# Values as plain products, a new order of the projections, the position transform ahead of attention, head outputs kept on chip

## What was changed

- Values are computed token-major as plain products (8 token tiles of 128 by blocks of 512 value columns, 16 matmuls each) on the same forms of h, and stored so that attention loads them without transposing. Each block sums halves of its weights on VectorE first.
- The projections run in a new order: ten query and key units of panel 0, then of panel 1, then the other own units alternating between the two panels, values of 1 and 0, then panels 2 and 3. The sums of squares are matmuls by a matrix of ones instead of additions on GpSimd; VectorE makes all forms of h; panel 0's x stays on chip between its two passes. ScalarE issues the stores, GpSimd only weight loads. Six PSUM banks serve the products.
- The position and channel transform is computed between the projections and attention; its operands are loaded during the last value blocks, and its result stays on chip.
- In attention, scores run one key tile further ahead, the squares move from ScalarE to GpSimd, the sum of squares shares the bank of the softmax sums, and head outputs are written into the tile that the merge reads. Five merge weight tiles are loaded during attention.
- The general waits between stages are replaced by single ones on most engines. x is laid out in DRAM by panel.

```diff
+    pair = [(2 * i, 2 * i + 1) for i in range(12)] + [(2 * i, 2 * i + 1) for i in range(18, 34)]
+    qk, gate, keys = pair[:12], pair[12:], pair[6:12]
+    order = []
+
+    def alone(P, ms):
+        order.append(('f', P, None))
+        order.extend(('u', P, m) for m in ms)
+
+    def values(P):
+        order.extend(('v', P, b) for b in range(3))
+
+    alone(0, qk[:10])
+    w1 = (1, len(order))
+    alone(1, qk[:10])
+    begins = len(order)
+    for m in qk[10:] + gate:
+        order.extend([('u', 0, m), ('u', 1, m)])
+    ws = (begins, len(order))
+    values(1)
+    begin2 = len(order)
+    values(0)
+    w2 = (begin2, len(order))
+    order.append(('f', 2, None))
+    values(2)
+    order.extend(('u', 2, m) for m in keys)
+    w3 = (w2[1], len(order))
+    alone(3, keys[:3])
+    values(3)
+    order.extend(('u', 3, m) for m in keys[3:])
...
+    first = [(0, s) for s in range(17)]
+    for x in range(24):
+        first.append((0, 17 + x))
+        if x < 16:
+            first.append((1, x))
+    for (lo, hi), steps in ((w1, [(1, s) for s in range(16, 41)]),
+                            (ws, [(3, s) for s in range(17)] + [(2, s) for s in range(17)]),
+                            (w2, [(2, s) for s in range(17, 41)]),
+                            (w3, [(3, s) for s in range(17, 41)])):
+        slots = [(i, s) for i in range(lo, hi) for s in range({'u': 4, 'v': 8, 'f': 0}[order[i][0]])]
+        for x, step in enumerate(steps):
+            at_slot.setdefault(slots[x * len(slots) // len(steps)], []).append(step)
...
+    x0 = [nc.alloc_sbuf_tensor_at(f"b_x0{k}", [128, 1024], F32, offset=BASE + 4 * K1 * k) for k in range(14)]
+    x0 = [t[:] for t in x0] + [rpb[:, 0, :], rpb[:, 1, :]]
...
-                    e.matmul(pb[use % 8][:], lhsT=onesb[:], rhs=acc[P % 2][:, j * 512:(j + 1) * 512], start=True, stop=True).then_inc(*r_mm.mark(P, j))
+                    ins = e.matmul(pb[6 + j][:], lhsT=onesb[:], rhs=sqb[s % 2][:, j * 512:(j + 1) * 512], start=s == 0, stop=s == 15, skip_group_check=True)
+                ins.then_inc(*sq_sum.mark(P, s))
...
+            if u['kind'] == 'v':
+                H = hop[HOP[P]]
+                for t in range(8):
+                    sl = slice(t % 4 * 128, t % 4 * 128 + 128)
+                    use = u['bank'][t]
+                    if use >= 6:
+                        w.wait_ge(*bank_free(use - 6))
+                    for k in range(16):
+                        c = (0 if k < 8 else 4) if t < 4 else (3 if k < 8 else 1)
+                        w.wait_ge(*formed.when(P, k % 8, c))
+                        if c in (0, 1):
+                            ci = u['comb'] + k % 8 // 2
+                            w.wait_ge(*combined.when(ci))
+                            rhs = cview(ci % 7)[:, k % 2, :]
+                        else:
+                            wi = u['w'][k // 4]
+                            w.wait_ge(*w_in[wi % 6].when(wi))
+                            rhs = wview(wi % 6)[:, k % 4, :]
+                        ins = e.matmul(pb[use % 6][:], lhsT=H[:, c, k % 8, sl], rhs=rhs, start=k == 0, stop=k == 15)
+                    ins.then_inc(*product.mark(i, t))
+                    form(u['slots'][t])
...
+                e.activation(out=sqb[s % 2][:], in_=src, func=AF.Square, scale=1.0).then_inc(*squared.mark(P, s))
...
+        def sum_halves(u):
+            for x in range(4):
+                ci = u['comb'] + x
+                lo, hi = u['w'][x // 2], u['w'][2 + x // 2]
+                w.wait_ge(*w_in[lo % 6].when(lo))
+                w.wait_ge(*w_in[hi % 6].when(hi))
+                if ci >= 7:
+                    w.wait_ge(*product.when(*comb_last[ci - 7]))
+                k0 = x % 2 * 2
+                e.tensor_tensor(out=cview(ci % 7), in0=wview(lo % 6)[:, k0:k0 + 2, :], in1=wview(hi % 6)[:, k0:k0 + 2, :], op=ALU.add).then_inc(*combined.mark(ci))
...
+                    elif k0 == 'v':
+                        w.wait_ge(*combined.when(entries[i0]['comb'] + 3))
+                        w.wait_ge(*product.when(i0, 7))
...
-                if 0 < s < 16:
-                    n = P * 32 + s
-                    w.wait_ge(*squared.when(P, s))
-                    if s > 1:
-                        w.wait_ge(*sq_sum.when(P, s - 1))
-                    e.tensor_tensor(out=a[:], in0=a[:], in1=xr[n % 4][:], op=ALU.add).then_inc(*sq_sum.mark(P, s))
-                elif s >= 17 and (s - 17) % 3 == 2:
-                    k = (s - 17) // 3
-                    hk = hb[k % 2]
-                    w.wait_ge(*formed.when(P, k, 'b'))
-                    e.tensor_tensor(out=H[:, 6, k, :], in0=hk[:, 1, :], in1=H[:, 1, k, :], op=ALU.add).then_inc(*formed_p.mark(P, k, 6))
-                    e.tensor_tensor(out=H[:, 5, k, :], in0=H[:, 0, k, :], in1=hk[:, 0, :], op=ALU.add).then_inc(*formed_p.mark(P, k, 5))
...
+                if P == 3 and u['m'] == 0:
+                    for n in f_outs:
+                        w.wait_ge(*stored[n % 4].when(n))
+                    w.wait_ge(*formed.end())
+                    w.wait_ge(*sq_sum.end())
+                    w.wait_ge(*last_product(2))
+                    g.attention_preload(e, w)
...
+        for u in range(8):
+            position(u)
+            if u > 0:
+                channel(u - 1)
+        channel(7)
+        w.wait_ge(*folded.end())
         score(0)
         score(1)
-        waiting = None
-        for i, (si, c, kc) in enumerate(items):
+        waiting = []
+        for x in range(n_items + 1):
+            if x + 2 < n_items:
+                score(x + 2)
+            if x == 0:
+                continue
+            i = x - 1
+            si, c, kc = items[i]
             h, qb = steps[si]
-            if i + 2 < n_items:
-                score(i + 2)
             w.wait_ge(*exped.when(i))
             w.wait_ge(*v_in[h % 2].when(h))
+            if i == 0:
+                w.wait_ge(*ycopy.end())
             if kc == 0 and si > 0:
                 w.wait_ge(*scaled.when(si - 1, c))
             for j in range(2):
-                ins = e.matmul(pacc[c][j][:], lhsT=vh[h % 2][:, kc, j * 128:(j + 1) * 128], rhs=pT[:, i % 8, :], start=kc == 0, stop=kc == 31)
+                ins = e.matmul(pacc[c][j][:], lhsT=vh[h % 2][:, kc, j * 128:(j + 1) * 128], rhs=pT[:, i % 8, :], start=kc == 0, stop=kc == 31, skip_group_check=True)
             ins.then_inc(*valued.mark(i))
-            if kc % 4 == 1 and waiting is not None:
-                ones_product(*waiting)
-                waiting = None
+            if c == 1 and si > 0 and kc == 7:
+                sum_squares(e, w, si - 1)
+            late = c == 1 and si > 0
+            if waiting and (kc in (1, 13, 14, 15, 17, 21, 25, 29) if late else kc % 4 == 1):
+                ones_product(*waiting.pop(0))
             if kc % 4 == 3:
-                waiting = (si, c, kc)
-            if si > 0 and c == 0 and kc == 20:
-                sum_squares(si - 1, i)
...
-                ins = e.scalar_tensor_tensor(out=on[si % 2][:, j, :], in0=oo[:, j, :], scalar=gss[:, j:j + 1], in1=rstd[:], op0=ALU.mult, op1=ALU.mult)
+                ins = e.scalar_tensor_tensor(out=on_all[:, qb, 2 * h + j, :], in0=oo[:, j, :], scalar=gss[:, j:j + 1], in1=rstd[:], op0=ALU.mult, op1=ALU.mult)
...
+        for si in range(n_steps):
+            w.wait_ge(*diffed.when(si))
+            if si > 0:
+                w.wait_ge(*ss_mm.when(si - 1))
+            for j in range(2):
+                ins = e.tensor_tensor(out=sq[:, j, :], in0=oo[:, j, :], in1=oo[:, j, :], op=ALU.mult)
+            ins.then_inc(*sqd.mark(si))
+            if si == n_steps - 4:
+                g.merge_prefetch(e, w)
...
-                e.dma_start_transpose(out=vh[b][:, c0:c0 + 8, :], in_=g.vT_scr[2 * h:2 * h + 2, :, c0 * 128:(c0 + 8) * 128].rearrange("a p n -> (a p) n")).then_inc(*v_in[b].mark(h))
+                e.dma_start(out=vh[b][:, c0:c0 + 8, :], in_=g.v_scr[h, :, c0:c0 + 8, :]).then_inc(*v_in[b].mark(h))
...
+                if dc == 0:
+                    if tb == 2:
+                        g.last_sum_squares(e, w)
+                        w.wait_ge(*g.c_scaled.when(23, 0))
+                    w.wait_ge(*g.c_normed.when(20 + tb))
...
-        for tb in range(4):
-            e.dma_start(out=on_all[:, tb, :, :], in_=g.oT_scr[tb]).then_inc(*on_in[tb].mark('o'))
-            e.dma_start(out=y_all[:, tb, :, :], in_=g.yT_scr[tb]).then_inc(*on_in[tb].mark('y'))
```

More of the change, by code:

```diff
@@ L127, in bank @@
         return len(uses) - 1
[L129 to L140, removed]
     loaded = False
     for i, (kd, P, m) in enumerate(order):
-        e = {'kind': kd, 'P': P, 'm': m, 'i': i, 'pre': [], 'slots': [[], [], [], []]}
-        if i == 0:
-            e['pre'] = first
+        e = {'kind': kd, 'P': P, 'm': m, 'i': i, 'pre': first if i == 0 else []}
+        e['slots'] = [at_slot.get((i, s), []) for s in range(8)]
         if kd == 'f':
@@ L151, in projection_plan @@
             nout += 2
```

(195 more changed lines are left out.)

597 lines of the change are left out of this document (280 added, 317 removed).

## What the kernel has to compute

```python
h = rmsnorm(x, g_mix)                      # x: (4, 4096, 2048)
z = h @ w_in                               # (b, s, 9216): q 1536 | k 1536 | v 1536 | f 512 | gate_a 2048 | gate_f 2048
q, k = partial_rope(q), partial_rope(k)    # 6 heads, two q and two k of 128 each, values of 256
p = softmax(q k^T / sqrt(128))             # (b, h, 2, q, s)
o = (p[:, :, 0] - lam * p[:, :, 1]) @ v
o = rmsnorm(o, g_subln) * (1 - LAMBDA_INIT)
branch_a = o @ w_attn_branch
fm = real(fft2(f, axes=(positions, group channels)))   # 4 groups of 128 channels
branch_f = fm @ w_four_branch
x = x + (sigmoid(gate_a) * branch_a + sigmoid(gate_f) * branch_f) @ w_out
h2 = rmsnorm(x, g_ffn)
x = x + (silu(h2 @ w_gate) * (h2 @ w_up)) @ w_down
return rmsnorm(x, g_final)
```

## The kernel as it stood

| what | value |
|---|---|
| time, median of 3 runs | 5139.03 us (5135.98 to 5139.41) |
| profiled execution's own time | 5132.71 us |
| its span, slowest core | 5131.1 us |
| PE busy | 4530.1 us (88%), 20560 matmuls |
| DVE busy | 2620.9 us (51%) |
| ACT busy | 1595.8 us (31%) |
| POOL busy | 477.9 us (9%) |
| granted TensorE clock, mean of the core | 0.961 |
| share of PE in the chain that ended last | 78% |

### One profiled run, no edit

How to read it: one execution, slowest core, us unless ns; L and a number is a source line. 1 busy time by engine, 2 the same in 40 slices (tenths; PEclk the granted TensorE clock), 3 DMA queues, 4 the chain that set the end, 5 groups by cost and what they waited for, 6 DMA issues and landing times.

```text
span 5131.1 us, 65790 instructions; the slowest of 8 cores (5105.1 to 5131.1 us)
## 1 busy us (share of the span) xinstructions
PE 4530.1 (88%) x20560; PEld 2014.1 (39%) x20560; DVE 2620.9 (51%) x4076; ACT 1595.8 (31%) x2632; POOL 477.9 (9%) x596
## 2 busy tenths in 40 slices
PE   1687999956796999999996599979999999999997
PEld 0233444422342444444442244434444444444443
DVE  4765444576653444444443155466665226777312
ACT  1211222222124888888885100111111001111000
POOL 4410000044100000000000000000000000000000
PEclk9898999988898999999998899989999999999999
DMA  7754333477554022022002445975554666676454
GB/s 188 184 128 103 87 85 91 105 206 187 120 117 85 11 46 44 12 44 44 13 11 66 139 120 141 232 181 90 85 89 87 161 155 131 131 134 112 86 108 129
DMA packets 277376, 550.12 MB, mean 107 GB/s; under 512 B 74544, under 2 KB 127792, under 8 KB 274992
## 3 DMA queue, kind: packets, MB, share of 16 engines
q0 software_dynamic: 67392, 241.20, 28.7%
q1 hardware_dynamic: 209648, 304.71, 19.6%
HBM read 673.74 MB, written 100.66 MB: 151 GB/s over the span
## 4 chain that ended last, share of the span: by engine, by line
PE 78%; DVE 7%; DMA 6%; issue 3%; ACT 3%; SPq 2%; POOL 1%; ACTq 0%; DVEq 0%; POOLq 0%
PE pb L1284 21%; PE pb L334 17%; PE pb L798 12%; PE pb L1306 12%; PE pb L769 6%; PE pb L1247 3%; PE pb L1260 3%; PE pb L776 2%; DMA b_x<-xT 1%; ACT c_p L845 1%; DMA e_x<-xT 1%; PE pb L352 1%; PE pb L1252 1%; PE pb L1026 1%; DMA b_rp<-rope_s 1%
## 5 line engine op out<-in xcount | busy, mean ns | idle before, releaser
L798 PE MATMUL pb<-c_p,c_v 128*128 128x512 bf16 x3072 | 914.5, 379 | 50.1 <-ACT c_p L845 50.0
L845 ACT ACTIVATE c_p<-pb 128x512 bf16<-128x512 f32 x1536 | 891.4, 596 | 215.6 <-PE pb L769 173.6
L334 PE MATMUL pb<-b_h,b_c 128*128 128x512 bf16 x3680 | 830.6, 385 | 86.5 <-ACT b_tx L416 84.2
L1284 PE MATMUL pb<-e_h,e_c 128*128 128x512 bf16 x3520 | 774.1, 379 | 0.0
L769 PE MATMUL pb<-c_q,c_k 128*128 128x512 bf16 x1536 | 583.0, 380 | 59.4 <-DMA c_q<-q_scr 37.7
L1306 PE MATMUL pb<-e_a,e_w 128*128 128x512 bf16 x2816 | 608.1, 379 | 0.0
L334 PEld LDWEIGHTS pb<-b_h,b_c 128*128 128x128 bf16 x3680 | 363.3, 99 | 542.3 <-issue 124.4
L921 DVE TENSOR_TENSOR c_gs<-c_p 128x1024 bf16<-128x1024 bf16 x384 | 265.7, 692 | 508.0 <-ACT c_p L845 504.9
L1284 PEld LDWEIGHTS pb<-e_h,e_c 128*128 128x128 bf16 x3520 | 344.4, 98 | 415.6 <-issue 0.5
L334 PE MATMUL pb<-b_h,b_w 128*128 128x512 bf16 x1472 | 352.5, 390 | 168.9 <-DVE b_h L470 158.4
L798 PEld LDWEIGHTS pb<-c_p,c_v 128*128 128x128 bf16 x3072 | 292.8, 98 | 434.1 <-issue 111.6
(11 more groups left out here) (135 smaller groups left out, 4001.7 us busy)
## 6 DMA issues: line engine op xcount, KB each, us to landing
e_w<-w_gu POOLq DMA_DIRECT2D x176, 512.0 KB, 7.6
b_w<-w_z POOLq DMA_DIRECT2D x132, 512.0 KB, 7.8
b_x<-xT SPq DMA_DIRECT2D x128, 512.0 KB, 5.7
e_w<-w_dn POOLq DMA_DIRECT2D x64, 512.0 KB, 7.4
e_w<-w_o POOLq DMA_DIRECT2D x32, 512.0 KB, 7.6
e_x<-xT SPq DMA_DIRECT2D x64, 256.0 KB, 7.7
x_scr<-e_x SPq DMA_DIRECT2D x64, 256.0 KB, 7.1
e_hx<-x_scr SPq DMA_DIRECT2D x64, 256.0 KB, 5.7
```

The costliest lines, as they stand in the source:

```text
L334: ins = e.matmul(pb[use % 8][:], lhsT=lhs(k), rhs=hop[P % 2][:, c, k, :], start=first and k == 0, stop=k == 7, skip_group_check=True)
L798: ins = e.matmul(pacc[c][j][:], lhsT=vh[h % 2][:, kc, j * 128:(j + 1) * 128], rhs=pT[:, i % 8, :], start=kc == 0, stop=kc == 31)
L845: e.activation(out=pT[:, i % 8, :], in_=psc[i % 3][:], func=AF.Exp, scale=scale).then_inc(*exped.mark(i))
L1284: ins = e.matmul(bank((hf, ff, b))[:], lhsT=lhs[:, k, :], rhs=h_ops[:, c, k, :], start=first and k == 0, stop=k == 7, skip_group_check=True)
```

## Expected

TensorE bounds the kernel, idle at stage seams and projection waits. Gains of 57 (projections), 33 (seam into attention), 93 (attention to merge) and 50 us (attention) sum to 233, from 5139 to about 4905 us; 8 in 10 between 4820 and 4985.

## On the chip

New time over old: 0.9734, so faster.

| | before | after |
|---|---|---|
| time | 5139.2 us (median) | 5002.3 and 5003.3 us |
| ratio | | 0.9734, 95% interval 0.971 to 0.9757 |
| span of the profiled execution, slowest core | 5131.1 us | 5000.8 us |
| PE busy, matmuls | 4530.1 us, 20560 | 4638.8 us, 20864 |
| granted clock, mean of that core | 0.961 | 0.969 |

The account below looks back on a forecast made before the run.

Parts of the forecast that it names:

- The seam into attention: Between the last projection and attention, 1562 to 1600 us: shrinks to about 5 us, a gain of 33 us.
- Transform ahead of attention and no way through DRAM: Last head to first merge product, 167 us: 62 us of transform matmuls and about 12 us waiting remain, gaining 93 us.
- Attention 50 us shorter: In attention: scores a step further ahead and no square on ScalarE return about 50 of 1186 us.
- The start: Before the first product: gains little, 19 MB load at 183 GB/s, first product near 110 us.
- Joints between value blocks: In the value projections: third weight tile waits for the block before; eleven joints at about 10 us make 110 us.
- The allowance of 60 us for VectorE in the rope units and for lowered clock in the projections: In the projections: 60 us allowed for VectorE in rope units and lowered clock; projections end near 1505 us.
- The range: Whole kernel: predicted 4905 us, 8 in 10 between 4820 and 4985 us.
- The rival to the other side: Value joints cost 30 us each, attention's sum bank 8 us in each of 24 steps; near 5150 us; slower 0.03.

## Review

### Why the prediction missed

**The measured outcome.** The kernel became 136 us faster (5139 to 5003 us) because TensorE no longer idles at the seams between stages (the 205 us between projections, attention and merge, of which 62 are the transform's matmuls, shrank by about 126 net), and because attention is denser (70 us); 61 us of that went back in the projections. Loading the transform's operands at the seam again cost 31 us; putting attention's score order back cost 35 us.

**The seam into attention, said to shrink from 38 to 5 us: right.** TensorE went from the last projection (1623.6 us) to the transform in 2.2 us. Before, 22.6 of the 38 us were the issue of the four transposing loads of values, which the sync engine had ahead of the loads of the queries. The chain of before (SPq is that engine's queue):

```profile
1570.65 12.27 SPq L955
...
1582.96 3.60 SPq L955
1586.60 3.27 SPq L955
1589.92 3.42 SPq L955
```

**Transform ahead of attention and no way through DRAM, said to bring 93 us: right.** From the last projection to attention with the whole transform there are 68.7 us, where 62 are its matmuls. 4 us of waiting are left there, where 12 were allowed. The sum at both seams was to be 126 us and is 137, or 126 after taking off the 11 us of merge matmuls that before ran inside the wait.

**Attention 50 us shorter: right in kind, 20 us small.** 70 us, half of them by the scores that run one key tile further ahead (the kernel took 35 us more without that). The sum of squares, which before held a score bank in 23 steps (21.7 us), was not in my sum; that it and the squares moved off ScalarE are the other half is read from the waits and not shown by a run.

**The start, said to gain little, with a first product near 110 us: right, 16 us cautious.** It stood at 94.2 us; the loads came at 245 GB/s in place of the 183 that I took.

**Joints between value blocks, said to cost eleven times 10 us: right, 19 us small.** A block's third weight tile goes into a slot that the block before frees only at its end, and the first summed weights need it. From 957 to 1324 us 1217 matmuls (263 us at 0.216) took 367 us, and the last three blocks 108 us for 83: together 129 us. With the first two weight slots, and the buffers of the summed weights, freed at half of a block the kernel took 4877 us, 126 us less.

**The allowance of 60 us for VectorE in the rope units and for lowered clock in the projections: wrong, and this is the step that failed.** What it had to hold was 177 us. The parts, each the stretch less its matmuls at 0.216 us: 59 us in the first rope units (94 to 414 us; query and key columns, which are rotated by position), 86 in the alternating units (414 to 957 us, 2116 matmuls with the sums), 32 and under 1 among the later keys. These are the window of the alternating units on the slowest core, and TensorE's and ScalarE's longest waits between 94 and 414 us:

```profile
414.00:957.00 543.00, 484.88 (x2116) 210.01 (x2116) 206.97 (x317) 157.64 (x224) 18.96 (x36) 0.96 0.42 104
```

```profile
PE ps L359 <- ACT b_tx L520: 35.3, 11, 7.4
...
ACT b_o L533 <- DVE b_ty L686: 132.7, 19, 17.3
```

The larger part is the alternating units. I had counted the 128 sums of squares as 28 us of matmuls and placed the queues of TensorE side by side with ScalarE's only for the start. Inside the alternating units nearly each sum makes TensorE wait for a Square, ScalarE's squaring of the x tile, that stands in ScalarE's queue behind the last output tiles of the very unit that TensorE has just finished: 31 waits, 53.8 us, and then matmuls at a lower clock. Of the 86 us, 58 are idle time of TensorE and 28 are slower matmuls (484.9 us busy for 457). In the windows of that stretch the granted clock is 0.94 to 0.98, between the levels 1.2 and 2.4 GHz, where before it was 1.00 with TensorE never idle. With TensorE's sums issued two slots later (a slot is a place between products where such steps are woven in), nothing else changed, the stretch took 460 us in place of 543 and the kernel 4924.6 us in place of 5002.8, from one execution. With the later sums and the earlier freed weight slots together it took 4799.1 us, 78 us less than with the freed slots alone.

The other 91 us, in the units that are not alternating, are by themselves 31 more than I allowed. In the first rope units TensorE waits for ScalarE's copy of a product (35.3 us), and ScalarE, with older output tiles ahead of that copy in its queue, waits for VectorE (132.7 us at one line), which is busy 233 of the 320 us. This is the wait that I had named and sized too small. With the later sums it stayed, at 36.5 us, and no run changed it by itself.

The single terms balance as 16 less at the start, 19 more at the joints and 117 more here: 120 us, and the projections ended 118 us later than forecast.

The Trainium skill, page "TensorE: Matmul & The Clock Gate", section "Wait — 56ns, not 53.3ns?", gives 215.7 ns from start to start of 512-column matmuls at the full clock and 426.7 ns at the low one. The trace agrees on the first with 0.216 us (188.38 us for 872). For the second it agrees too: behind one wait for a Square the weight loads of the next products start at 628.09, 628.51, 628.94 and 629.37 us, 0.42 to 0.43 us apart, and 16 matmuls there, part of them at the low clock, take 4.58 us against 3.46.

**The range.** Its upper end, 4985 us, left 80 us for all unseen waits. One unseen wait, repeated 31 times, was worth 78, and without it the kernel stood inside the range (4924.6 us). The rival to the other side, joints of 30 us and 8 us of waiting on the sum bank in each of attention's 24 steps, was added up wrongly: its terms are 220 and 192 us over the forecast, which makes about 5317 us and not 5150. Neither came: the joints cost 129 us in all, and TensorE's waits in attention have no row for that bank.

### What to carry to other kernels

A small instruction that is woven into a long stretch of another engine's work costs what the in-order queues on both sides make it wait, times the number of places: look at what stands ahead of its producer, and let the consumer ask for it a few slots later. When a ring of buffers is shared by blocks that need more than half of it, order the block so that the buffers the next one needs first are finished first. Time at a seam between stages is whole-kernel time: of the 143 us without matmuls at the two seams here the change returned about 126.

### What the runs showed of the hardware

The issue of four transposing loads held the sync engine's queue for 12.27, 3.60, 3.27 and 3.42 us, where each query load behind them took 0.41 to 0.57 us to issue. This was not in my reading of the seam; of a seam of 38 us it is the largest part. Plain loads can hold the queue too: with the transform's operands loaded at the seam, six loads of its tables, 1 MB each, took 22.9 us to issue. What part of the 22.6 us the transposition itself has, no run shows.
